# Routing of both token tiles in one operation, and the logits in two passes

## What was changed

The routing steps of the two token tiles, which came one tile after the other, are one operation over both tiles where the operation allows it. The low and high parts of the router weights stand side by side, so that a pass with the tokens' high part computes 72 columns (both), and a second pass with their low part computes 36; VectorE adds the two halves. The count of tokens per expert starts when the choice is made, and the gates are made behind that. ScalarE makes the high parts straight from the residual, with the scale, and the plain scaled tokens after the routing's exponentials; VectorE makes the low parts, in front of the logits, in place of GpSimd. The number of further blocks of an expert is one comparison and one sum. (Left out of the diff: the views of the weights' parts, a wait in a branch that these inputs do not enter, and the removed body of `route_tokens`, which stands above.)

```diff
@@ -357,7 +357,8 @@
         w_small = scratch[0][:, 0:DT * (N_LOGITS + LOWRANK)].rearrange("p (t n) -> p t n", t=DT)
         result_split = split("result", P, D)[:, :]
         back_split = [ctx.enter_context(nc.sbuf_tensor(f"back_{i}", [P, T], F32R))[:, :] for i in range(2)]
-        small_split = split("w_small", P, DT, N_LOGITS + LOWRANK)
+        small_both = ctx.enter_context(nc.sbuf_tensor("w_small", [P, DT, 2, N_LOGITS + LOWRANK], F32R))
+        small_split = Split(small_both[:, :, 0, :], small_both[:, :, 1, :])
         w_router, w_lowrank = small_split[:, :, 0:N_LOGITS], small_split[:, :, N_LOGITS:]
         gate_w2 = sb("gate_w2", LOWRANK, 2 * P)
         pool_w = sb("pool_w", P, 4, P)
@@ -764,12 +765,16 @@
                 norm("router")
                 normed_ready("router")
                 for t in range(TT):
+                    hi_and_lo = loose[0][:, 2 * t * N_LOGITS:2 * (t + 1) * N_LOGITS]
                     for k in range(DT):
-                        last = three(loose[t][:, 0:N_LOGITS], normed[:, k, t * P:(t + 1) * P], w_router[:, k, :],
-                                     k == 0, k == DT - 1)
-                    last.then_inc(*M("routing_tensor", "logits", t))
+                        x = normed[:, k, t * P:(t + 1) * P]
+                        e.matmul(hi_and_lo.rearrange("p (h n) -> p h n", h=2), x.hi, small_both[:, k, :, 0:N_LOGITS],
+                                 start=(k == 0), stop=False, skip_group_check=True)
+                        last = e.matmul(hi_and_lo[:, 0:N_LOGITS], x.lo, w_router.hi[:, k, :], start=False,
+                                        stop=(k == DT - 1), skip_group_check=True)
+                last.then_inc(*M("routing_tensor", "logits"))
                 rank = loose[2]
-                e.wait_ge(*W("routing_vector", "routed"))
+                e.wait_ge(*W("routing_vector", "chosen"))
                 for t in range(TT):
                     pieces = [(before_me, 0)] if t == 0 else [(ones, 0), (before_me, 1)]
                     for i, (which, jt) in enumerate(pieces):
...
@@ -1291,19 +1297,20 @@
                 norm("router", normed, vector("norm2_g"))
                 e.wait_ge(*W("inverse_rms", "router"))
                 for t in range(TT):
+                    e.activation(by_rows(work_split.hi[:, t, :]), by_columns(resid[:, t, :]), ACT.Copy,
+                                 scale=rms_of("router")[:, t:t + 1]).then_inc(*M("work_hi", t))
+                r = by_tile(route)
+                group8, one = r[:, :, 36:44], r[:, :, 112:128]
+                e.wait_ge(*W("routing_vector", "group_max"))
+                for t in range(TT):
+                    last = e.activation((lb[:, 28:32], stats[:, 56:60])[t], group8[:, t, 0:N_GROUPS], ACT.Exp,
+                                        bias=one[:, t, 8:9], accum_out=one[:, t, 9:10])
+                last.then_inc(*M("routing_scalar", "group_exp"))
+                e.wait_ge(*W("routing_vector", "top_difference"))
+                e.activation(one[:, :, 12:13], one[:, :, 11:12], ACT.Exp).then_inc(*M("routing_scalar", "second_exp"))
+                for t in range(TT):
                     e.activation(work[:, t, :], resid[:, t, :], ACT.Copy, scale=rms_of("router")[:, t:t + 1]).then_inc(
                         *M("work", t))
-                    e.wait_ge(*W("work", t))
-                    e.activation(by_rows(work_split.hi[:, t, :]), by_columns(work[:, t, :]), ACT.Copy).then_inc(
-                        *M("work_hi", t))
-                for t in range(TT):
-                    r = route[:, t * 128:(t + 1) * 128]
-                    one = r[:, 112:128]
-                    e.wait_ge(*W("routing_vector", "group_max", t))
-                    e.activation(r[:, 56:60], r[:, 0:N_GROUPS], ACT.Exp, bias=one[:, 8:9],
-                                 accum_out=one[:, 9:10]).then_inc(*M("routing_scalar", "group_exp", t))
-                    e.wait_ge(*W("routing_vector", "top_difference", t))
-                    e.activation(one[:, 12:13], one[:, 11:12], ACT.Exp).then_inc(*M("routing_scalar", "second_exp", t))
                 e0, e1, d0, d1 = (lb[:, 4 * i:4 * i + 4] for i in range(3, 7))
                 e.wait_ge(*W("routing_vector", "bound_logits"))
                 e.activation(e0, d0, ACT.Exp)
...
@@ -1775,76 +1782,96 @@
                     projected("mix", n_out, s)
 
             def route_tokens():
...
+                r, pk = by_tile(route), by_tile(picks[:, :])
+                logits, group8, top8, hot = r[:, :, 0:36], r[:, :, 36:44], r[:, :, 44:52], r[:, :, 52:56]
+                own, top2, pick1, pick2, one = (r[:, :, 56:88], r[:, :, 88:96], r[:, :, 96:104], r[:, :, 104:112],
+                                                r[:, :, 112:128])
+
+                def column(i, n):
+                    return one[:, :, i:i + 1].broadcast_to([P, TT, n])
+
+                def among(n):
+                    return index[:, 0:n].unsqueeze(1).broadcast_to([P, TT, n])
+
+                def bias(at, n):
+                    return logit_bias[:, at:at + n].unsqueeze(1).broadcast_to([P, TT, n])
+
+                def by_group(x, t):
+                    return x[:, t, :].rearrange("p (g e) -> p g e", g=N_GROUPS)
+
+                def to_groups(x, t):
+                    return x[:, t, :].unsqueeze(1).broadcast_to([P, N_GROUPS, PER_GROUP])
+
+                def in_group(t):
+                    return hot[:, t, :].unsqueeze(2).broadcast_to([P, N_GROUPS, PER_GROUP])
+
+                e.memset(group8, -3.0e38)
+                for t in range(TT):
+                    e.wait_ge(*W("work_hi", t))
+                    e.scalar_tensor_tensor(by_rows(work_split.lo[:, t, :]), by_columns(resid[:, t, :]),
+                                           rms_of("router")[:, t:t + 1], by_rows(work_split.hi[:, t, :].bitcast(F32)),
+                                           ALU.mult, ALU.subtract).then_inc(*M("work_lo", t))
+                e.wait_ge(*W("routing_tensor", "logits"))
+                settled(e.tensor_reduce(logits, loose[0][:, 0:4 * N_LOGITS].rearrange("p (t h n) -> p t n h", t=TT, h=2),
+                                        AX.X, ALU.add))
+                settled(e.tensor_tensor(logits, logits, rms_of("router").unsqueeze(2).broadcast_to([P, TT, N_LOGITS]),
+                                        ALU.mult))
+                e.tensor_tensor(own, logits[:, :, N_GROUPS:], bias(N_GROUPS, N_EXPERTS), ALU.add)
+                settled(e.tensor_tensor(group8[:, :, 0:N_GROUPS], logits[:, :, 0:N_GROUPS], bias(0, N_GROUPS), ALU.add))
+                e.max(top8[:, 0, :], group8[:, 0, :])
+                settled(e.max(top8[:, 1, :], group8[:, 1, :]))
+                e.tensor_scalar(one[:, :, 8:9], top8[:, :, 0:1], -1.0, None, ALU.mult).then_inc(
+                    *M("routing_vector", "group_max"))
+                e.max_index(pk[:, 0, :], top8[:, 0, :], group8[:, 0, :])
+                settled(e.max_index(pk[:, 1, :], top8[:, 1, :], group8[:, 1, :]))
+                settled(e.tensor_copy(one[:, :, 0:8], pk))
+                settled(e.tensor_tensor(hot, among(N_GROUPS), column(0, N_GROUPS), ALU.is_equal))
+                for t in range(TT):
+                    last = e.tensor_tensor(by_group(logits[:, :, 0:N_EXPERTS], t), by_group(own, t), in_group(t), ALU.mult)
+                settled(last)
+                e.wait_ge(*W("routing_scalar", "group_exp"))
+                e.reciprocal(one[:, :, 10:11], one[:, :, 9:10])
+                settled(e.tensor_reduce(group8, logits[:, :, 0:N_EXPERTS].rearrange("p t (g e) -> p t e g", g=N_GROUPS),
+                                        AX.X, ALU.add))
+                e.max(top2[:, 0, :], group8[:, 0, :])
+                settled(e.max(top2[:, 1, :], group8[:, 1, :]))
+                e.tensor_tensor(one[:, :, 11:12], top2[:, :, 1:2], top2[:, :, 0:1], ALU.subtract).then_inc(
+                    *M("routing_vector", "top_difference"))
+                e.max_index(pk[:, 0, :], top2[:, 0, :], group8[:, 0, :])
+                settled(e.max_index(pk[:, 1, :], top2[:, 1, :], group8[:, 1, :]))
+                settled(e.tensor_copy(one[:, :, 0:8], pk))
+                e.tensor_tensor(pick1, among(PER_GROUP), column(0, PER_GROUP), ALU.is_equal)
+                settled(e.tensor_tensor(pick2, among(PER_GROUP), column(1, PER_GROUP), ALU.is_equal))
+                settled(e.tensor_tensor(group8, pick1, pick2, ALU.add))
+                for t in range(TT):
+                    last = e.tensor_tensor(by_group(chosen[:, :, :], t), to_groups(group8, t), in_group(t), ALU.mult)
+                last.then_inc(*M("routing_vector", "chosen"))
+                e.wait_ge(*W("routing_scalar", "second_exp"))
+                settled(e.tensor_scalar(one[:, :, 13:14], one[:, :, 12:13], 1.0, None, ALU.add))
+                settled(e.reciprocal(one[:, :, 14:15], one[:, :, 13:14]))
+                settled(e.tensor_tensor(one[:, :, 13:14], one[:, :, 14:15], one[:, :, 10:11], ALU.mult))
```

(36 more changed lines are left out.)

## The program it belongs to

```python
def rmsnorm(x, g):
    return x * rsqrt(mean(x * x, axis=-1) + EPS) * g
...
def hier_moe(n, w_grp, b_grp, w_exp, b_exp, w1, w3, w2):
    x = n.reshape(M, D)                                  # 256 tokens x 1024
    g_logits = (x @ w_grp) + b_grp                       # 4 groups
    g_idx = jnp.argmax(g_logits, axis=-1)
    g_prob = softmax(g_logits)[g_idx]
    e_logits = ((x @ w_exp) + b_exp).reshape(M, N_GROUPS, EXPERTS_PER_GROUP)[g_idx]   # 8 per group
    top_v, top_i = lax.top_k(e_logits, 2)
    gate = jax.nn.softmax(top_v, axis=-1) * g_prob
    expert_id = g_idx * EXPERTS_PER_GROUP + top_i
...
    # every chosen expert e, on its own tokens xb (w1, w3: 1024x512, w2: 512x1024):
    y = (silu(xb @ w1[e]) * (xb @ w3[e])) @ w2[e]
    # out[token] += gate * y
...
def reference(...):
    h = x + hybrid_mixer(rmsnorm(x, norm1_g), ...)       # once
    h = h + hier_moe(rmsnorm(h, norm2_g), ...)           # once, the stage of the change
    x = rmsnorm(h, final_norm_g)
    # then two layers of: feed-forward, HGRN2 and pooling mixer, cross attention, feed-forward
```

## Baseline

| | before |
|---|---|
| time, median of 3 (lowest to highest) | 1997.33 us (1996.83 to 2001.56) |
| the profiled execution: its time, its span | 2001.65 us, 1999.6 us |
| mean granted TensorE clock | 0.963 of full speed |
| TensorE matmul busy | 1817.3 us (91%) |
| VectorE busy | 979.3 us (49%) |
| ScalarE busy | 766.6 us (38%) |
| GpSimd busy | 43.6 us (2%) |
| HBM read | 425.51 MB |
| chain of waits: TensorE, DMA, VectorE, ScalarE | 72%, 14%, 8%, 3% |

### Its profile

How to read it: one execution, slowest core, us unless ns; L and a number is a source line. 1 busy time by engine, 2 the same in 40 slices (tenths; PEclk the granted TensorE clock), 3 DMA queues, 4 the chain that set the end, 5 groups by cost and what they waited for, 6 DMA issues and landing times.

```text
span 1999.6 us, 26423 instructions
## 1 busy us (share of the span) xinstructions
PE 1817.3 (91%) x11008; PEld 1444.3 (72%) x11008; DVE 979.3 (49%) x1399; ACT 766.6 (38%) x1123; POOL 43.6 (2%) x34
## 2 busy tenths in 40 slices
PE   6988599989889869999889999999999898999997
PEld 6865444334343359999768889998999787879997
DVE  3664411101010046666965466666666785546664
ACT  4433311001010044446444454445444644545443
POOL 0000100000000000000200000000000020000000
PEclk9988599999999979999989999999999889999999
DMA  8424099999999966555335435565555334534550
GB/s 279 150 82 146 2 383 421 421 421 421 421 421 421 420 230 201 183 186 176 123 127 169 126 127 189 190 193 168 183 183 201 122 117 147 170 104 159 182 166 32
DMA packets 194969, 428.31 MB, mean 214 GB/s; under 512 B 9872, under 2 KB 136096, under 8 KB 170272
## 3 DMA queue, kind: packets, MB, share of 16 engines
q1 hardware_dynamic: 188960, 420.50, 58.0%
q10 hardware_dynamic: 5888, 6.08, 1.0%
HBM read 425.51 MB, written 1.05 MB: 213 GB/s over the span
## 4 chain that ended last, share of the span: by engine, by line
PE 72%; DMA 14%; DVE 8%; ACT 3%; issue 2%; ACTq 0%; DVEq 0%
PE bank L529 19%; PE bank L530 18%; PE bank L531 18%; DMA arena<-in_expert_w 13%; PE bank L841 6%; PE bank L878 2%; DVE chunk_lo L1523 2%; PE bank L603 1%; PE bank L574 1%; PE bank L818 1%; ACT chunk_hi L1121 1%; PE bank L820 1%; PE bank L1070 1%; PE bank L629 1%; PE bank L890 1%
## 5 line engine op out<-in xcount | busy, mean ns | idle before, releaser
L1523 DVE TENSOR_TENSOR chunk_lo<-arena,chunk_hi 128x1024 fp32r<-128x1024 f32 x416 | 510.4, 1253 | 268.8 <-ACT chunk_hi L1121 268.7
L529 PE MATMUL bank<-normed_T_hi,chunk_hi 128*128 128x256 f32 x1824 | 517.7, 284 | 8.6 <-DVE normed_T_lo L1554 7.0
L1121 ACT ACTIVATE chunk_hi<-arena 128x1024 fp32r<-128x1024 f32 x416 | 425.0, 1050 | 245.2 <-PE bank L531 245.2
L530 PE MATMUL bank<-normed_T_lo,chunk_hi 128*128 128x256 f32 x1824 | 514.2, 282 | 0.0
L531 PE MATMUL bank<-normed_T_hi,chunk_lo 128*128 128x256 f32 x1824 | 514.1, 282 | 0.0
L529 PEld LDWEIGHTS bank<-normed_T_hi,chunk_hi 128*128 128x128 f32 x1824 | 345.6, 189 | 14.8 <-issue 8.8
L530 PEld LDWEIGHTS bank<-normed_T_lo,chunk_hi 128*128 128x128 f32 x1824 | 345.9, 190 | 3.7
L531 PEld LDWEIGHTS bank<-normed_T_hi,chunk_lo 128*128 128x128 f32 x1824 | 345.7, 190 | 0.0
L529 PE MATMUL bank<-chunk_hi,mix_T_hi 128*128 128x512 f32 x512 | 205.4, 401 | 2.0 <-issue 1.1
L530 PE MATMUL bank<-chunk_lo,mix_T_hi 128*128 128x512 f32 x512 | 203.2, 397 | 0.0
L531 PE MATMUL bank<-chunk_hi,mix_T_lo 128*128 128x512 f32 x512 | 203.1, 397 | 0.0
(11 more groups left out here) (309 smaller groups left out, 1959.1 us busy)
## 6 DMA issues: line engine op xcount, KB each, us to landing
arena<-in_expert_w SPq DMA_DIRECT2D x192, 1024.0 KB, 24.3
arena<-in_ffn_w SPq DMA_DIRECT2D x132, 1024.0 KB, 5.3
arena<-in_w_in SPq DMA_DIRECT2D x32, 1024.0 KB, 6.3
arena<-in_xa_wkv SPq DMA_DIRECT2D x16, 1024.0 KB, 5.4
arena<-in_w_out SPq DMA_DIRECT2D x12, 1024.0 KB, 5.1
arena<-in_xa_wq SPq DMA_DIRECT2D x8, 1024.0 KB, 5.1
arena<-in_xa_wo SPq DMA_DIRECT2D x8, 1024.0 KB, 5.0
k_T<-in_mem ACTq DMA_DIRECT2D x2, 1024.0 KB, 4.8
```

The lines of the kernel that those rows point to most:

```text
L529: e.matmul(out_ap, lhs.hi, rhs.hi, start=first, stop=False)
L530: e.matmul(out_ap, lhs.hi, rhs.lo, start=False, stop=False)
L1121: e.activation(chunk_part(c, chunks[c % CHUNKS].hi), chunk_source(c), ACT.Copy).then_inc(*M("chunk_hi", c))
L1523: e.tensor_tensor(lo, chunk_source(c), hi.bitcast(F32), ALU.subtract).then_inc(*M("chunk_lo", c))
```

## Forecast, written ahead of the run

It took the routing as uncovered, with DMA idle, ahead of a DMA-bound expert stage. The count 10.5 us earlier and 0.5 us in the plan, about 11 us off 1997.3 us, gave 1986.2 us, range 1982.5 to 1990.5 us.

## Timing with the edit

Change in run time: -0.59%.

| | before | after |
|---|---|---|
| time, median of 6 (lowest to highest) | 1997.26 us (1995.88 to 2001.56) | 1986.64 us (1981.92 to 1992.01) |
| ratio to before, with its 95% interval | | 0.9941 (0.9929 to 0.9953) |
| the profiled execution: its time, its span | 2001.65 us, 1999.6 us | 1985.64 us, 1983.8 us |
| mean granted TensorE clock | 0.963 | 0.969 |
| TensorE matmul busy | 1817.3 us | 1810.9 us |

The change made the kernel 10.6 us faster by the medians; by the ratio, 0.9941, it is 11.8 us, with an interval of 9.4 to 14.2 us.

What follows compares the result with a forecast made beforehand.

Steps and rivals of the forecast that it cites:

- idle DMA in the routing: Between mixer and experts: DMA engines idle, all 13 slots full, next expert load waiting for a matmul of the first pair.
- a DMA-bound expert stage behind it: Expert stage after the routing: runs at the DMA's limit, 1.01 busy at 421 GB/s, so earlier loads carry to the end.
- Count 10.5 us earlier: Routing: the count of tokens per expert starts near 214 us in place of 224.57 us.
- The logits end near 208.8 us: Start of routing: 32 matmuls in place of 48, at 0.22 us each plus a little, end near 208.8 us.
- a little extra for the wide matmuls: Logits: the wide matmuls cost a little above 0.22 us each; no size given.
- the second guess: Before the choice: VectorE's two low parts end about when the logits do or up to 1 us later.
- About 5 us for the choice: Routing on VectorE: one pass over both tiles, some 30 instructions up to the choice, takes 5 us.
- Tile 0's excess put down to GpSimd: Routing before: tile 0's 10.98 against 6.79 us is a 1.86 us copy and 2.68 us cast beside GpSimd's low parts.
- the sum: Whole kernel: earlier count and shorter plan together take about 11 us off 1997.3 us.
- 0.5 us in the plan: Plan behind the count: the shorter comparison saves 0.5 us more.
- The clock as the way to a slower kernel: Start of expert stage: TensorE kept at half clock for 15 us of work, some 14 us more, about 2000 us; slower 0.02.

## Looking back

### Why the prediction was right

The prediction gave 1986.2 us (1982.5 to 1990.5); measured were 1986.64 us, a ratio of 0.9941 (0.9929 to 0.9953).

**Main cause: the routing stretch stands alone on the path, and the change shortened it.** From the start of the logits to the first expert matmul the profiled kernel took 47.84 us before and 35.57 us after, 12.27 us less, against 10.6 us between the medians and 9.4 to 14.2 us by the interval. Most of it is VectorE's choice of experts for both token tiles: from its first step to the count of tokens 17.75 us before and 4.59 us after, of which 2.37 us are given back because that first step now waits for the logits of both tiles and the low parts. With a pause of 20.95 us put into the routing of the changed kernel the time rose by 20.85 us, to 2007.49 us, and DMA moved nothing in it. In all eight kernels the stretch from the first expert matmul to the first load of the dense layers took 437.70 to 437.95 us with DMA at a share of 1.00: it is moved as a whole, never shortened or stretched. Both steps of the argument, idle DMA in the routing and a DMA-bound expert stage behind it, held.

| kernel | logits to first expert matmul, us | median time, us |
|---|---|---|
| before | 47.84 | 1997.26 |
| before, GpSimd's low parts moved behind the routing | 46.26 | 1997.74 |
| that, and ScalarE's scaled tokens moved behind the exponentials | 42.93 | 1993.96 |
| after, tile after tile again | 39.36 | 1991.7 |
| after, three passes and count behind the gates again | 39.22 | 1990.21 |
| after, tokens' parts made as before | 37.89 | 1992.04 |
| after | 35.57 | 1986.64 |
| after, with a pause of 20.95 us | 57.13 | 2007.49 |

The medians follow the stretch only roughly: the kernel with the tokens' parts made as before is 2.3 us longer in the stretch and 5.4 us in the median, and the six runs of the changed kernel alone span 10 us. The pause is the one step large against that spread; the worth of each part below is therefore read from the traces.

**Count 10.5 us earlier: right, 10.79 us measured** (23.13 to 12.34 us from the logits' start). Undone in three separate variants of the changed kernel, joining the tiles is worth 4.2 us, the two passes and the early count together 3.9 us (2.7 us before VectorE's first step, 1.2 us behind it), and the new way of making the tokens' parts 1.6 us. That leaves 1.1 us that none of the three gives. The parts are not independent: moving GpSimd and ScalarE's early work out of the way was worth 4.2 us up to the count in the kernel before.

**The logits end near 208.8 us, a little extra for the wide matmuls: slightly too long.** Counted from the logits' start (201.44 us before) that is 7.4 us. There was nothing extra: the 32 matmuls started 0.21 us apart whether 72 or 36 columns wide and took 7.0 us. It did not matter, because the second guess held: VectorE's two low parts, which the prediction had end up to 1 us behind the logits, were done 0.7 us behind them, 7.75 us after the logits' start. So taking off the third pass saved 3.4 us of TensorE, of which 0.7 us was given back to the low parts. With three passes again the first routing step came 2.69 us later.

**About 5 us for the choice: right, 4.59 us.** Steps on two tiles cost hardly more than steps on one (a reduction 0.29 in place of 0.22 us, a cast 0.17 us in both). Made tile after tile the same stretch took 8.8 us: 3.6 and 3.7 us for the two choices and 1.5 us for tile 0's gates between them.

**Tile 0's excess put down to GpSimd: half of the cause.** The prediction read 10.98 us for tile 0 against 6.79 us for tile 1 and gave the 4.2 us between them to GpSimd's low parts, which stand beside a copy of 1.86 us and a cast of 2.68 us. The cause of those two was right: moved away, both took 0.17 us. But tile 0 then took 9.5 us, only 1.5 us less, and no gain in time shows (ratio 0.9996, 0.9985 to 1.0007), because VectorE's next step waited 3.20 us for an exponential that ScalarE could start only after its scaled tokens, high parts and a table load of 1.28 us. Only with ScalarE's scaled tokens moved behind the exponentials too did tile 0 fall to 6.77 us and the time to 1993.96 us. The change moves both, and the sum used the estimate of 5 us for the joined choice and not this reading, so the wrong half cost it nothing: that is luck. The step missed a wait that was hidden under another one. The trace of before does not show it as a wait, but it has the rows from which it could be worked out:

```profile
209.36 1.28 ACT L1303 ACT_TABLE_LOAD   x1
...
212.60 0.15 DVE L1802 TENSOR_SCALAR scratch<-scratch 128x1 f32<-128x1 f32 x1
...
212.78 0.30 ACT L1303 ACTIVATE scratch<-scratch 128x4 f32<-128x4 f32 x1 [2.14 <-DVE scratch L1802]
```

ScalarE was free for the exponential at 210.64 us. Without the copy's and the cast's holds, 1.69 and 2.51 us, VectorE would have asked for it near 208.6 us, so about 2 of the 4.2 us would have remained (an estimate from these rows).

What GpSimd holds fits a rule of the Trainium skill, "SBUF — State Buffer", section "Who interferes with whom": VectorE's copies, casts and tensor_scalar steps in their two-port modes share a port pair with GpSimd that one engine holds for a whole instruction while the other is blocked; a step with two inputs in SBUF contends with a GpSimd instruction that reads SBUF; other VectorE instructions with at most one SBUF input pass. The traces agree: a copy, a cast, a 128x2 tensor_scalar (2.44 us) and a two-operand tensor_tensor (0.82 us, to the end of GpSimd's work) were held; two MAX8 of 0.17 and 0.15 us and a copy out of PSUM of 0.68 us beside a running GpSimd were not.

**0.5 us in the plan: right, 0.46 us** (13.96 to 13.50 us). The shorter comparison was not undone by itself, but with each of the other parts undone in turn the plan still took 13.49 to 13.50 us.

**The clock as the way to a slower kernel: it did not come, and went the other way.** The prediction feared that the half clock would last into the expert stage. That stage was granted 1.00 in all eight kernels, also behind the routing with the pause of 20.95 us in it. TensorE is granted half of its clock (1.2 of 2.4 GHz) through logits, routing and plan in both kernels. In the gather it rises to full, about 6.2 us into it before and 3.8 us into it after, with TensorE busy without a gap from its start; the gather took 10.75 us before and 9.73 us after, at mean grants of 0.71 and 0.81. The prediction had no such 1.0 us. Since the gather took 9.31 to 10.75 us over the eight kernels, in no order of how long the routing was (10.40 us with the longest, 10.67 us in the kernel before with only GpSimd's low parts moved), this microsecond is not claimed for the change; what sets the moment stays open.

**The profiled span fell by 15.8 us, more than the 12.27 us.** The other 3.5 us are 1.15 us in the mixer and 2.40 us in the dense layers, whose stretch was between 1304.8 and 1308.3 us over the eight traces with the same code, and the mixer's end between 199.58 and 202.67 us. One pair of profiles can't carry a claim of that size; the medians (10.6 us) and the ratio (11.8 us) are nearer to the stretch than the spans are.

### What to carry to other kernels

Look for a stretch in which the engine that bounds the next stage is idle (here DMA, 0 GB/s for 37 us before the change): here a pause of 20.95 us put there came through in full, and so, as far as the spread of the times can show, did what was cut. Joining independent small chains into one chain of wider steps was the largest part here, since most steps cost nearly the same for twice the data. Before counting the gain of taking one holder away, walk through the queue of every engine on that chain and ask when it would have been free; the second wait has no row until the first is gone, but the rows of that engine's own queue are there. And put what the chain doesn't need (gates, scaled tokens) behind its signal, not in front of it.

### What the runs showed that was not expected

- GpSimd held a VectorE step on 128x2 values for 2.44 us where it takes 0.17 us: the hold lasts to the end of GpSimd's operation (2.84 us long), however short the step.
- A float32r matmul at half clock with 128 stationary columns starts every 0.21 us with 36 or with 72 moving columns; the 36 further columns were free.
- Making one tile's parts of 128x1024 values with every eighth element read took 2.1 us on ScalarE and 2.1 us on VectorE; ScalarE's operation of the same size on elements in order took 1.13 to 1.15 us.
- Loading ScalarE's table took 1.28 us, and the next activation started 0.01 to 0.02 us behind it when its input was there (load at 208.18 us, activation at 209.48 us, with GpSimd's low parts moved behind the routing). The Trainium skill, "ScalarE: Activation LUTs", section "What ACT_TABLE_LOAD costs", gives about 1283 ns, which agrees, and some 1380 ns more for a drain, of which these rows show nothing: the activation before the load ended at 208.17 us.
